# Moving the steps of the query product, and of two borders between stages, in a two-block float32 transformer kernel

### What is the reference?

```python
# first block, second layer: three query groups, then the gate (in_b), then out_b
proj = rmsnorm(x, norm_b) @ w_in_b                 # (256, 2048) @ (2048, 4 * 2048)
q = apply_rope(q_all[:, :, g], cos, sin)           # g = 0, 1, 2
o_g, lse_g = dilated_window_attention(q, k_shared, v_shared, window, dilation)
merged = jnp.sum(softmax(lses)[..., None] * outs, axis=0)
x = x + (merged * jax.nn.silu(gate)) @ w_out_b
# ...
# second block: adaptive factors, a gated mixer, then latent attention
shift, scale, gate = split(silu(c) @ ada_w + ada_b)        # "ada" below
x = x + gate * (y @ a_w_out)                               # out_g
h_kv = rms_norm(x, kv_norm_g) * (1.0 + kv_scale) + kv_shift
c_kv, k_r = split(h_kv @ w_dkv)                            # dkv
h = rms_norm(x, norm_g) * (1.0 + scale) + shift
c_q, z = split(h @ w_in)                                   # in_q, and z in z_uq
q = rms_norm(c_q, g_qa) @ w_uq                             # uq
```

### What does the change do?

It moves work in four places; no arithmetic is added or left out. In the query product the rotation pieces of each block go one step earlier, and the 32 pieces of adaptive factors are dealt out as 11, 4, 4, 4 and 9 over the five sets in place of 8, 8, 8, 8 and 0; the last gate block is handled at the end of the fifth set and its transposes come one unit later. At the latent border the last unit of `out_g` goes tile by tile, older squares are taken earlier, and each tile's root, reciprocal and first rows go by themselves. Weight halves go ahead of the conversions of activations in `dkv`. The first `z_uq` unit goes ahead of the transposes of the first queries, with these after its third chunk of four.

```diff
-ADA_STEPS = [{0: 1, 1: 1, 2: 1, 3: 1, 5: 1, 7: 1, 8: 1, 11: 1}] + 3 * [{1: 2, 2: 1, 3: 1, 8: 1, 10: 1, 11: 2}] + [{}]
+ADA_STEPS = [{0: 1, 1: 2, 2: 1, 3: 1, 4: 1, 5: 1, 6: 1, 7: 2, 10: 1}] + 3 * [{1: 2, 7: 1, 10: 1}] + \
+    [{1: 1, 3: 1, 7: 1, 10: 2, 11: 1, 12: 1, 14: 2}]
...
 # VectorE, set_step
                 if j and q == 0:
-                    rope_query(j - 1, 2, ((0, 0), (0, S)))
+                    rope_query(j - 1, 2, ((0, S),))
                 lo_half(n, 0)
+                if j and q == 0:
+                    rope_query(j - 1, 2, ((1, 0),))
...
                 if j and q == 0:
-                    rope_query(j - 1, 2, ((1, 0), (1, S)))
-                if j < 4 and 4 <= q < 8:
-                    rope_query(j, 0, ((q // 2 - 2, q % 2 * S),))
-                if j < 4 and q in (9, 10):
-                    rope_query(j, 1, ((q - 9, 0), (q - 9, S)))
+                    rope_query(j - 1, 2, ((1, S),))
+                if j < 4 and 3 <= q < 7:
+                    rope_query(j, 0, ((q // 5, (q + 1) % 2 * S),))
+                if j < 4 and 8 <= q < 11:
+                    rope_query(j, 1, ((0, 0),) if q == 8 else ((0, S), (1, 0)) if q == 9 else ((1, S),))
+                if j < 4 and q == 11:
+                    rope_query(j, 2, ((0, 0),))
...
+                if j == 4 and q == 15:
+                    apply_gate(3)
...
 # VectorE, out_b (apply_gate(3) was behind add_ada at q == 0)
-                if q == 1:
-                    split_heads(3)
                 if q != 15:
                     split_lo(n0 + 2 + q)
+                    if q == 1:
+                        split_heads(3)
                     add_ada(m0 + q)
-                if q == 0:
-                    apply_gate(3)
 # TensorE
-            product("out_b", 0, xb, before=await_heads, then=lambda q: turn_heads(3) if q == 0 else None)
+            product("out_b", 0, xb, before=await_heads, then=lambda q: turn_heads(3) if q == 1 else None)
...
 # TensorE, out_g and the latent border
-                    product("out_g", 4 * half + b, X, first_group=None if b else g0)
+                    last = half and b == 3
+                    product("out_g", 4 * half + b, X, first_group=None if b else g0, qs=range(3) if last else None,
+                            n0=None)
+                    if last:
+                        product("out_g", 7, X, qs=(3,), n0=4 * 7 + 3, by_tile=True)
...
-            pe.wait_ge(rows_begun, 1)
             for g in range(2):
-                turn(TURN0["xq"] + g, tiles(side, 2 * P * g))
+                await_turn_bank(TURN0["xq"] + g)
+            for t in range(NT):
+                pe.wait_ge(rows_begun, t + 1)
+                for g in range(2):
+                    for cc in range(2):
+                        at = (2 * g + cc) * P
+                        last = pe.transpose(turn_bank[(TURN0["xq"] + g) % 2][:, cc * S + t * P:cc * S + (t + 1) * P],
+                                            side[:, t, at:at + P], ident)
+                    if t:
+                        last.then_inc(turned, 1)
...
 # ScalarE, out_g: squares of block b - 1 at q == 1 of block b (were behind q == 3), then
             for t in range(NT):
...
-                last = act.activation(stat[:, 2 + t:3 + t], stat[:, 68 + t:69 + t], ACT.Sqrt, scale=1.0 / D,
-                                      bias=stat[:, 66 + t:67 + t])
-            last.then_inc(rms_ready, 1)
+                act.activation(stat[:, 2 + t:3 + t], stat[:, 68 + t:69 + t], ACT.Sqrt, scale=1.0 / D,
+                               bias=stat[:, 66 + t:67 + t]).then_inc(rms_ready if t else tile_rms, 1)
+                if t == 0:
+                    split_hi(UNIT0["dkv"] + 1)
...
 # ScalarE and VectorE, dkv: the weight half is ahead of the two groups of rows
             for q in range(4):
+                split_hi(n0 + q)
                 for i in range(2):
                     late_modulated(2 * q + i)
-                split_hi(n0 + q)
...
-            add_ada(8 * ADA0["out_g"] + 31)
-            take_ada(ADA0["out_g"] + 3)
             for q in range(4):
+                split_lo(UNIT0["dkv"] + 4 + q)
                 for g in (2 * q, 2 * q + 1):
                     split_rows(xa, 2 * g, 8 + g)
-                split_lo(UNIT0["dkv"] + 4 + q)
+                if q == 0:
+                    add_ada(8 * ADA0["out_g"] + 31)
+                    take_ada(ADA0["out_g"] + 3)
...
 # TensorE, latents: the transposes of kr come at q == 1 (were at q == 2, with those of cq)
 # ScalarE: copy_turned of kr behind the first of three split_hi; and, behind take_gates of in_q block 1,
+            steps.did(act.activation(stat[:, 70:71], eps, ACT.Sqrt))
...
 # VectorE, residual_rows: reciprocal and the first 512 columns tile by tile, then the other columns
 # TensorE, queries
-            turn_queries(g0, 1, 0)
-            for g in (TURN0["kr"], g0 - 2, g0 - 1):
-                pe.wait_ge(turn_free[g % 2], g // 2 + 2)
+            def first_queries(q, cc):
+
+                if q == 0 and cc == 2:
+                    turn_queries(g0, 1, 0)
+                    for g in (TURN0["kr"], g0 - 2, g0 - 1):
+                        pe.wait_ge(turn_free[g % 2], g // 2 + 2)
...
                     product("z_uq", None, xa, b0=Z_BLOCK0 + 2, bs=2, us=6, j=j, qs=(2 * h, 2 * h + 1), n0=3 * h,
+                            mid=first_queries if before is None else None,
                             then=lambda q: latent_step(3 * h + q, j, before))
```

More of the change, by code:

```diff
@@ L132 @@
 ADA0 = {"in_a": 0, "out_a": 4, "kv": 6, "in_b": 10, "out_b": 14, "in_v": 16, "in_uz": 20, "out_g": 28}
-ADA_STEPS = [{0: 1, 1: 1, 2: 1, 3: 1, 5: 1, 7: 1, 8: 1, 11: 1}] + 3 * [{1: 2, 2: 1, 3: 1, 8: 1, 10: 1, 11: 2}] + [{}]
+ADA_STEPS = [{0: 1, 1: 2, 2: 1, 3: 1, 4: 1, 5: 1, 6: 1, 7: 2, 10: 1}] + 3 * [{1: 2, 7: 1, 10: 1}] + \
+    [{1: 1, 3: 1, 7: 1, 10: 2, 11: 1, 12: 1, 14: 2}]
+assert sum(sum(table.values()) for table in ADA_STEPS) == 32
 VECTORS = [("norm_a", 16), ("scale_a", 16), ("norm_kv", 16), ("norm_b", 16),
@@ L303, in build @@
         gate_out, gate_in, tile_done = sem("gate_out"), sem("gate_in"), sem("tile_done")
+        tile_rms = sem("tile_rms")
         kn_rms, kn_ready = sem("kn_rms"), sem("kn_ready")
@@ L370, in _ @@
             n0, m0 = UNIT0["in_b"] + 4, 8 * ADA0["in_b"] + 2
-            for table in ADA_STEPS:
-                for q in range(SET_UNITS if table else GATE_UNITS):
+            for j, table in enumerate(ADA_STEPS):
+                for q in range(SET_UNITS if j < 4 else GATE_UNITS):
                     load_unit(n0)
@@ L763, in latents @@
                         turn(TURN0["ckv"] + i, tiles(ubuf, 2 * P * i))
-                elif q == 2:
+                elif q == 1:
                     pe.wait_ge(xn_ready, 3)
                     turn(TURN0["kr"], [(t * P, small[:, 384 + t * RD:384 + (t + 1) * RD]) for t in range(NT)])
+                elif q == 2:
                     pe.wait_ge(xn_ready, 4)
@@ L1129, in set_step @@
                     copy_q((q - 8) // 3, j)
-                if j == 4 and q in (4, 8, 12):
-                    take_gate(q // 4 - 1)
+                if j == 4 and q in (4, 8, 12, 15):
+                    take_gate(3 if q == 15 else q // 4 - 1)
                 if j == 4 and q in (5, 9, 13):
@@ L1168, in _ @@
                 if q == 0:
-                    take_gate(3)
-                elif q == 1:
-                    split_heads(3)
                     act.wait_ge(gated, 4)
@@ L1272, in _ @@
                 for b in range(4):
-                    only_split("out_g", 4 * half + b)
+                    n0 = UNIT0["out_g"] + 16 * half + 4 * b
+                    for q in range(3 if half and b == 3 else 4):
+                        split_hi(n0 + 2 + q)
+                        if half == 1 and b and q == 1:
+                            act.wait_ge(res_ready, 4 + b)
+                            for t in range(NT):
+                                steps.did(act.activation(ubuf[:, t, :], res[:, t, (b - 1) * NB:b * NB], ACT.Square,
+                                                         accum_out=block_sums[:, t, b - 1:b]))
                     if half == 0:
@@ L1277, in _ @@
                             hi_of(TURN0["yg"] + g, lambda cc: chunk(xa, 2 * (g - 8) + cc))
[L1278 to L1282, removed]
             steps.wait()
@@ L1349, in _ @@
                 split_hi(UNIT0["in_q"] + 4 + 2 + q)
-            copy_turned(TURN0["kr"], kr_t, RD, n=S)
+                if q == 0:
+                    copy_turned(TURN0["kr"], kr_t, RD, n=S)
             for i in range(2):
@@ L1577, in residual_rows @@
             def residual_rows(n_rms):
[L1579 to L1587, removed]
+                for t in range(NT):
+                    dve.wait_ge(rms_ready if t else tile_rms, n_rms if t else 1)
+                    steps.did(dve.reciprocal(stat[:, 4 + t:5 + t], stat[:, 2 + t:3 + t]))
+                    steps.wait()
```

(18 more changed lines are left out.)

### What did one profiled run look like?

The page is one execution under the profiler, slowest core; times in us unless marked ns, Lnnn a source line. Parts: engine busy times, 40 slices in busy tenths (PEclk is TensorE's granted clock), DMA queues, the critical chain, the costliest instruction groups (busy, mean ns, idle before and its releaser), DMA issues.

```text
span 2177.0 us, 28718 instructions
## 1 busy us (share of the span) xinstructions
PE 2103.1 (97%) x9718; PEld 1744.1 (80%) x9718; DVE 1572.5 (72%) x2482; ACT 1091.8 (50%) x1693; POOL 13.7 (1%) x29
## 2 busy tenths in 40 slices
PE   7999999999999989999899999999999989999999
PEld 6888888888877777878688888888888878778877
DVE  5766777787778777757777778787787767556655
ACT  5444554444434334645644454454444456767752
POOL 0000000000000000000000000000000000000000
PEclk9999999999999999999999999999999999999999
DMA  7877678877546454467688787877787855543344
GB/s 284 304 280 255 239 272 319 307 280 280 198 152 222 170 195 156 155 215 286 225 306 290 279 310 282 302 290 282 290 298 288 285 203 192 186 149 136 135 141 169
DMA packets 94542, 522.86 MB, mean 240 GB/s; under 512 B 10416, under 2 KB 10704, under 8 KB 49136
## 3 DMA queue, kind: packets, MB, share of 16 engines
q1 hardware_dynamic: 91520, 506.84, 64.1%
q0 software_dynamic: 2384, 10.57, 1.5%
q10 hardware_dynamic: 544, 4.19, 0.5%
HBM read 517.36 MB, written 4.21 MB: 240 GB/s over the span
## 4 chain that ended last, share of the span: by engine, by line
PE 88%; DVE 5%; ACT 4%; issue 2%; DMA 1%; ACTq 0%; SPq 0%; DVEq 0%
PE bank L489 80%; PE bank L511 2%; DVE w_lo L1487 2%; PE bank L631 2%; ACT w_hi L891 1%; DMA raw<-units 1%; PE bank L724 1%; DVE ada_raw L1506 1%; PE bank L534 0%; PE bank L823 0%; DVE rbuf L1597 0%; PE bank L821 0%; DVE rbuf L1610 0%; PE bank L568 0%; PE bank L543 0%
## 5 line engine op out<-in xcount | busy, mean ns | idle before, releaser
L891 ACT ACTIVATE w_hi<-raw 128x1024 fp32r<-128x1024 f32 (+2 forms) x702 | 725.1, 1047 | 859.3 <-PE bank L489 601.4
L1487 DVE TENSOR_TENSOR w_lo<-raw,w_hi 128x1024 fp32r<-128x1024 f32 (+2 forms) x702 | 834.9, 1206 | 373.0 <-ACT w_hi L891 370.5
L489 PE MATMUL bank<-w_hi,xa_hi 128*128 128x512 f32 x1952 | 777.6, 398 | 22.8 <-DVE ubuf L1601 18.3
L489 PE MATMUL bank<-w_hi,xa_lo 128*128 128x512 f32 x1952 | 765.9, 392 | 0.0
L489 PE MATMUL bank<-w_lo,xa_hi 128*128 128x512 f32 x1952 | 765.6, 392 | 0.0
L489 PEld LDWEIGHTS bank<-w_hi,xa_hi 128*128 128x128 f32 x1952 | 370.6, 190 | 101.8 <-DVE ubuf L1601 19.3
L489 PEld LDWEIGHTS bank<-w_hi,xa_lo 128*128 128x128 f32 x1952 | 369.7, 189 | 78.6
L489 PEld LDWEIGHTS bank<-w_lo,xa_hi 128*128 128x128 f32 x1952 | 370.6, 190 | 75.1
L489 PE MATMUL bank<-w_hi,xb_hi 128*128 128x512 f32 (+2 forms) x864 | 333.3, 386 | 2.5 <-DVE w_lo L1487 2.2
L489 PE MATMUL bank<-w_hi,xb_lo 128*128 128x512 f32 (+2 forms) x864 | 328.4, 380 | 0.0
L489 PE MATMUL bank<-w_lo,xb_hi 128*128 128x512 f32 (+2 forms) x864 | 328.3, 380 | 0.0
(11 more groups left out here) (246 smaller groups left out, 1244.5 us busy)
## 6 DMA issues: line engine op xcount, KB each, us to landing
raw<-units SPq DMA_DIRECT2D x345, 1024.0 KB, 4.9
ada_raw<-ada_units SPq DMA_DIRECT2D x256, 512.0 KB, 5.5
rows<-ln_rows POOLq DMA_DIRECT2D x8, 512.0 KB, 4.1
raw<-units SPq DMA_DIRECT2D x6, 576.0 KB, 4.2
res<-x SPq DMA_DIRECT2D x4, 512.0 KB, 8.0
held<-res ACTq DMA_DIRECT2D x1, 2048.0 KB, 13.3
rows<-norm_row POOLq DMA_DIRECT2D x2, 1024.0 KB, 6.1
res<-held ACTq DMA_DIRECT2D x1, 2048.0 KB, 8.6
```

Of the source, the lines that this page charges most:

```text
L489: last = pe.matmul(ps[t][:, 0:cols], l, r, start=c == 0 and k == 0, stop=c == CPU * units_of - 1 and k == 2)
L891: act.activation(half_of(w_hi, n0, i), half_of(raw, n0, i), ACT.Copy).then_inc(hi_done, 1)
L1487: dve.tensor_tensor(half_of(w_lo, n0, i), half_of(raw, n0, i), half_of(w_hi, n0, i), ALU.subtract)\
```

### How fast was the old version?

| | before |
|---|---|
| time, median of 3 (lowest, highest) | 2178.58 us (2178.52, 2178.64) |
| profiled execution: its own time, its span | 2178.7 us, 2177.0 us |
| TensorE matmul busy | 2103.1 us (97%) |
| VectorE busy | 1572.5 us (72%) |
| ScalarE busy | 1091.8 us (50%) |
| mean granted TensorE clock | 0.988 |
| DMA read, mean rate | 517.36 MB, 240 GB/s |

### What was predicted before the run?

The prediction took TensorE to bound the kernel, its matmuls busy for 97% of the span. Its terms, 31 + 5 + 6 + 4 + 1 = 47 us, gave 2131.5 us; it predicted 2132 us, between 2121 and 2147.

### What happened to the run time?

New time over old: 0.9744, so faster.

The kernel takes 2122.36 us (median of 4 runs, 2121.67 to 2122.67) where the kernel before took 2178.55 us (2176.56 to 2178.64): ratio 0.9744, 95% interval 0.9727 to 0.9761, 56 us less. The profiled execution after spans 2120.9 us, beside 2177.0 us before.

A forecast was written before the change was run, and what follows sets the result against it.

The forecast's parts named there:

- The main cause: Query product: four times, once a set, the third block waits for the rotation that frees its banks, 18.3 us in all.
- The sets: Query product: 31 of 35 us back, from waits of 18.3 and 7.7 us and 9 us of clock.
- The 9 us for the clock behind the four stands: Query product: the unit behind each wait takes 8.24 us, one ahead 5.48; up to 2.8 us each, estimated 9 us.
- The adaptive factors: Query product: VectorE has about 5 us a set less of them in the three dense sets.
- The gated heads: Border to out_b: wait of 4.8 us plus about 1.5 us of clock; 5 us back.
- The latent border: Wait of 7.5 us: about 4 us go, 2 more with the late adaptive piece and weight halves; 6 us.
- Queries and latents: Longest wait for queries is 4.3 us; 4 us back, and 1 us from the earlier square-root table.
- The strongest way to end slower: Score steps of four sets: VectorE delivers low weight halves late, 32 us new beside 25 regained, 2186 us; slower: 0.02.

### Why was the prediction right, and where its sizes were off?

It forecast 2132 us between 2121 and 2147, and 2122.4 us were measured: faster, as said, and near the low end of the range.

**The main cause.** It was said that the third block of each set waits for the rotation of the first, 18.3 us in all, and that with the rotation one step earlier this wait goes. With the rotation moved alone the kernel took 2146.0 us, 33.9 us less than before; with all of the change but this it took 2150.1 us, and the 18.3 us of waiting were back to the tenth. So the rotation is the greater part of the 56 us. Its last piece had been placed behind a read of what TensorE itself made last before it stopped; in the step before it lies beside a unit.

**The sets were sized too small: 31 us forecast, 38.2 measured.** The terms were 26 us of waits and 9 us of clock, of which 4 us were held back without a reason given. The waits came in full: TensorE stood for 26.0 us in the sets before and not at all after. The 9 us for the clock behind the four stands came too: the units there took 7.34, 8.24, 8.46 and 7.07 us, 9.2 us more than four units without a stand (5.47 us each). That the clock makes most of it was shown by giving TensorE idle products during its stands: the units behind took 5.74 to 5.78 us, 8.1 us less in all. The remaining 1.2 us is left at full clock too, behind a stand of 0.76 us. A fifth unit of 6.86 us, behind a stand of 2.17 us for rotated queries, adds 1.4 us that the forecast had not, and 1.5 us of TensorE's 12.1 us less of busy time are not traced. So the two terms that were off are the 4 us held back, of which nothing was lost, and some 3 us of slower matmuls behind the smaller stands or elsewhere.

**The adaptive factors** had been named beside the rotation, 5 us less of VectorE in each of three sets, with no gain of their own. They are the smaller part: with the old dealing and all else new the sets took 451.4 us in place of 446.4, 5.0 us more, with one wait of 1.4 us in each of three sets. The kernel's median was 2125.1 us, 2.7 us more, less than the spread of its runs (2123.3 to 2127.6).

**The gated heads: 5 us forecast, 7.5 measured.** The wait of 4.8 us went whole, and TensorE's busy time in that stretch fell from 70.8 to 68.1 us, 2.8 us where 1.5 us of clock had been put and 1.3 us of the sum held back. No run changed the gate alone. But from the end of the sets to the long run of `in_v` the kernel took 136.6 us before, 136.7 with the rotation alone, 130.3 with all but the rotation, 129.1 with the old dealing and all else new, and 129.7 after, so this gain comes neither from the rotation nor from the dealing, but from the rest of the change, of which the gate's handling lies in this stretch.

**The latent border: 6 us forecast, 5.3 measured.** Both terms came in nearly full, and new waits that had no term took part of them back. The waits for the residual's rows went from 7.5 to 2.7 us, 4.8 us where about 4 were forecast. For the late adaptive piece and the weight halves 2 us were forecast, and the wait of 1.8 us that ended with them is gone. The waits of TensorE there before (line numbers of the kernel before):

```profile
PE bank L489 <- DVE w_lo L1487: 1.8, 1, 1.8
...
PE bank L511 <- ACT wide L1308: 0.9, 1, 0.9
```

In the kernel after there is no wait for `w_lo` here, but the wait for a copy by ScalarE (`wide`) takes 1.5 us, and a new one for the low part of the first rows (`xb_lo`) 1.0 us. With 0.4 us less of busy time that makes the 5.3 us. The adaptive piece, moved behind the first rows, is still in the chain that ended last, as it was before at 1802.93 us. The chain of the kernel after (start us, us, what):

```profile
1759.81 1.28 DVE ada_raw L1530
...
1762.02 3.45 PE bank L492 x24
```

But TensorE no longer stands for it: its matmuls follow each other up to 1761.64 us, and the next one starts at 1762.02 us, where before it stood 1.81 us. The table load of 1.28 us ahead of the root, which the forecast took off the path, is off it: it now begins at 1730.46 us, beside the last unit of `out_g`, and the chain goes from `ubuf` at 1735.94 us straight to `stat` at 1736.70 us. The Trainium skill (ScalarE: Activation LUTs, What ACT_TABLE_LOAD costs) gives 1283 ns for the load and about 1380 ns of drain beside it. The trace of the kernel before agrees with the first and shows nothing of the second: the load lies 0.02 us behind the end of one instruction and 0.02 us ahead of the next.

**Queries and latents: 5 us forecast, 7.4 measured** (2.4 and 5.0). The waits for the first queries fell from 5.4 to 1.7 us in total and TensorE's busy time behind by 1.4 us. The 2.4 us are two waits, of 1.3 us for the copy of the rotated key part and of 0.9 us for the first keys, both of which are gone. Which of the moved weights, the earlier transposes and the earlier table (one root that nothing reads, added on ScalarE to load it) gave them was not tried.

**The strongest way to end slower** was that rotation pieces in the score steps make low weight halves late. It did not happen: in the sets TensorE had no wait for `w_lo`, and VectorE was busy for 360.0 of 446.4 us there.

### What carries over to other kernels?

Where an in-order engine frees a bank, look at what stands ahead of the freeing in its list: if that waits for the consumer's own last work, the consumer stands for all that lies between. Here it did so for the same 18.3 us with eight pieces of other work a set and with four. Price a stand of TensorE with what follows it, here 1.6 to 3.0 us of slower matmuls behind a stand of 3 to 5 us, and test that price by idle work in the stand. Move the piece that frees first; evening out the load behind it gave 5 us in the sets beside 33.

### What did the runs show of the hardware?

TensorE fell to half its clock after stands of only 3.1 and 5.05 us between long runs at full clock (0.51 from 546.24 to 549.40 us behind the first). In the kernel before, behind the second (stretch, length, busy us of the engines, granted clock):

```profile
629.66:634.95 5.29, 5.29 (x13) 4.13 (x13) 0.41 (x1) 0.00 (x0) 0.00 (x0) 0.50 0.52 198
635.00:638.00 3.00, 3.00 (x16) 2.46 (x15) 0.00 (x0) 0.00 (x0) 0.00 (x0) 0.99 0.00 0
```

Half is 1.2 GHz of 2.4. Behind the first one, which takes 0.59 us to the next start, twelve matmuls start about 0.43 us apart and the later ones 0.23 us. The Trainium skill (TensorE: Matmul & The Clock Gate, The HAM clock gate) gives 426.7 ns for 512 columns at the low clock, which this trace agrees with, and 215.7 ns at the high one; here it is 227 ns (5.45 us for 24), so the measured number stands.

With idle float32 products in the stand (five of 512 columns, 4.46 us) and 0.76 us of it left, the granted clock of the unit behind was 1.00:

```profile
627.86:633.40 5.54, 5.54 (x24) 4.56 (x25) 0.40 (x1) 0.00 (x0) 0.00 (x0) 1.00 0.51 189
```

The cost of the clock behind the same stand is not constant: the unit behind the first took 7.34 us in the kernel before, behind the others 8.24, 8.46 and 7.07 us, and 7.11 to 7.74 us with the rotation put back into the kernel after. Nor does the same stand always bring it. Behind stands of 2.34 and 2.17 us for rotated queries the next units took 5.48 and 5.49 us in the kernel before, and behind a third of 2.17 us 6.86 us, at a granted clock of 0.50 between 858 and 860 us. With the idle products earlier in each set, all three such stands of 2.17 us were followed by units of about 5.5 us.
